# Output projection of a mixing stage as three passes over high and low halves, with the normed rows kept in device memory

## What was changed

The output projection's weights and each mixed tile are split into a high half (ScalarE copies to `F32R`) and a low half (VectorE subtracts), and each product becomes three passes. The split weights take the room of the normed rows, so each tile's rows are stored to device memory and loaded again at the start of the up projection, and the borrowed buffers move into a new tile `room` or into K and V. The memsets of K and V on POOL now wait for the flipped page mask (`c_flip`), because the mask is built in their memory.

```diff
-        wo, wq, wx, mkT, mv = (R[n] for n in ("w_out", "w_xq", "w_xo", "mkT", "mv"))
-        mix = s.sb("mix", [P, 2, KT, P])
+        wq, wx, mkT, mv = (R[n] for n in ("w_xq", "w_xo", "mkT", "mv"))
+        wo, wo_lo = s.sb_twin("wo", [P, KT, D])
+        wo_hi = s.sb("wo_hi", [P, KT, D], F32R)
+        mix, mix_lo = s.sb_twin("mix", [P, 2, KT, P])
+        mix_hi = s.sb("mix_hi", [P, 2, KT, P], F32R)
+        room = s.sb("room", [P, 6, KT * P])
+        hnb = s.sb("hnb", [P, KT, P])
...
-        xs = hn_all[:, :, PT * P:NPAD]
+        xs = room[:, 2].rearrange("p (k n) -> p k n", n=P)
...
-        row, cum, mb = (hn_all[0:NB, i, 0:W_S] for i in range(3))
+        row, cum = (K[0:NB].rearrange("b t c -> b (t c)")[:, i * W_S:i * W_S + W_S] for i in range(2))
+        mb = V[0:NB].rearrange("b t c -> b (t c)")[:, 0:W_S]
...
+        parts = [(slice(None), slice(k, k + 4), bass.ts(c, CHUNK)) for c in range(2) for k in range(0, KT, 4)]
...
+                def store_hn(t):
+                    vn.wait(sp, back(t), "hT2")
+                    sp.dma_start(A["hn"][tile(t)], hnb[:]).then_inc(c_hn, 16)
...
+                for n, part in enumerate(parts):
+                    sp.dma_start(wo[part], A["w_out"][part]).then_inc(c_wo[n], 16)
...
+                    if t and t != AT + 1:
+                        store_hn(t - 1)
...
+                vS.wait(sp, 0, "hT2")
+                sp.dma_start(A["hn"][PT], xs).then_inc(c_st_s, 16)
+                store_hn(N - 1)
                 sp.wait_ge(c_st, 16 * PT)
-                sp.wait_ge(c_st_s, 16)
+                sp.wait_ge(c_hn, 16 * PT)
+                sp.wait_ge(c_st_s, 32)
...
+                def split_mix(t):
+                    act.wait_ge(c_mix[t % 2], 16 * (t // 2 + 1))
+                    act.activation(mix_hi[:, t % 2], mix[:, t % 2], ACT.Copy).then_inc(c_mhi, 1)
...
+                split_mix(0)
+                for n, part in enumerate(parts):
+                    act.wait_ge(c_wo[n], 16)
+                    act.activation(wo_hi[part], wo[part], ACT.Copy).then_inc(c_whi, 1)
+                split_mix(1)
                 norm_mix(0)
                 norm_x1(0)
+                split_mix(2)
                 norm_mix(1)
                 copy_q(0)
...
                         norm_x1(t + 1)
+                    if ok(t + 3):
+                        split_mix(t + 3)
                     if 0 < t <= NB:
                         page_exp(t - 1)
...
+                pool.wait_ge(c_flip, 1)
                 pool.memset(K[:, NPG], 0.0)
...
+                def split_mix(t):
+                    dve.wait_ge(c_mhi, t + 1)
+                    dve.tensor_tensor(mix_lo[:, t % 2], mix[:, t % 2], mix_hi[:, t % 2].bitcast(F32), ALU.subtract
+                                      ).then_inc(c_mlo, 1)
...
                 def gain_next(t):
                     pb.wait(dve, back(t), "flip2")
-                    if t == 9:
-                        dve.wait_ge(rec.c_st, 16 * rec.STORES)
-                    vn.done(dve.tensor_tensor(hn_all[:, :, bass.ts(tile(t), P)], p_t[:], bcast(R["g_pre_ffn"][:], P),
-                                              ALU.mult), "hT2")
+                    wait(dve, c_hn, 16 * back(t))
+                    vn.done(dve.tensor_tensor(hnb[:], p_t[:], bcast(R["g_pre_ffn"][:], P), ALU.mult), "hT2")
...
+                split_mix(0)
+                for n, part in enumerate(parts):
+                    dve.wait_ge(c_whi, n + 1)
+                    dve.tensor_tensor(wo_lo[part], wo[part], wo_hi[part].bitcast(F32), ALU.subtract).then_inc(c_wlo, 1)
+                split_mix(1)
                 page_mask()
                 dve.wait_ge(c_w1, 16)
                 gain_mix(0)
                 residual(0)
                 scale_x1(0)
+                split_mix(2)
                 page_mask_copy()
                 dve.wait_ge(c_w2, 32)
                 gain_query(0)
...
                     copy_probs(t)
+                    if ok(t + 3):
+                        split_mix(t + 3)
...
                     if lo == 0:
-                        pe.wait_ge(c_mix[t % 2], 16 * (t // 2 + 1))
+                        pe.wait_ge(c_mlo, t + 1)
                         vf.wait(pe, t - 1, "gm")
                     for c, k in pieces[2 * lo:2 * hi]:
                         if t == 0 and k % 4 == 0:
-                            pe.wait_ge(c_wo[2 * c + k // 4], 16)
-                        last = pe.matmul(p_mix[:, c], mix[:, t % 2, k], wo[:, k, bass.ts(c, CHUNK)],
-                                         start=k == 0, stop=k == KT - 1)
+                            pe.wait_ge(c_wlo, 2 * c + k // 4 + 1)
+                        n = bass.ts(c, CHUNK)
+                        pe.matmul(p_mix[:, c], mix_hi[:, t % 2, k], wo_hi[:, k, n], start=k == 0, stop=False)
+                        pe.matmul(p_mix[:, c], mix_hi[:, t % 2, k], wo_lo[:, k, n], start=False, stop=False)
+                        last = pe.matmul(p_mix[:, c], mix_lo[:, t % 2, k], wo_hi[:, k, n], start=False, stop=k == KT - 1)
...
+        chunk_of = [max(c for c, (at, n) in enumerate(chunks) if at <= t * P) if t else 0 for t in range(NT)]
+        for c, (at, n) in enumerate(chunks):
+            chunk_of = [min(k, c) if t * P < at + n else k for t, k in enumerate(chunk_of)]
+        c_hn = s.sems("hn", NCH)
...
+                for t in range(NT):
+                    sp.dma_start(hn_all[:, :, bass.ts(t, P)], A["hn"][t]).then_inc(c_hn[chunk_of[t]], 16)
...
-                for at, n in chunks:
+                for c, (at, n) in enumerate(chunks):
+                    act.wait_ge(c_hn[c], 16 * chunk_of.count(c))
                     act.activation(hn_hi[:, :, at:at + n], hn_all[:, :, at:at + n],
                                    ACT.Copy).then_inc(c_hi, 1)
...
-        hn, hn_lo = keep.sb_twin("hn", [P, KT, NPAD])
-        for n, shape in (("w_out", [P, KT, D]), ("w_xq", [P, KT, 256]), ("w_xo", [P, 2, D]), ("g_post_mix", [P, D]),
+        for n, shape in (("w_xq", [P, KT, 256]), ("w_xo", [P, 2, D]), ("g_post_mix", [P, D]),
                          ("g_post_x", [P, D]), ("g_pre_x", [P, KT]), ("g_pre_ffn", [P, KT])):
             R[n] = wt.sb(n, shape, side="right")
-        stage_mix(nc, A, R, hn)
+        stage_mix(nc, A, R)
         wt.close()
+        hn, hn_lo = keep.sb_twin("hn", [P, KT, NPAD])
         stage_ffn_up(nc, A, hn, hn_lo)
```

More of the change, by code:

```diff
@@ L2128, in _, with stage_mix @@
                 outT(PT - 1)
-def stage_mix(nc, A, R, hn_all):
+def stage_mix(nc, A, R):
     with Scope(nc, "mc") as s:
         ident = R["masks"][:, M_ID]
-        wo, wq, wx, mkT, mv = (R[n] for n in ("w_out", "w_xq", "w_xo", "mkT", "mv"))
-        mix = s.sb("mix", [P, 2, KT, P])
+        wq, wx, mkT, mv = (R[n] for n in ("w_xq", "w_xo", "mkT", "mv"))
[5 more added lines that the diff above has]
+        hnb = s.sb("hnb", [P, KT, P])
         x = s.sb("x", [P, 3, D])
@@ L2173, in stage_mix @@
         Q = spare[:, 4:9].rearrange("p a b -> p (a b)")[:, 0:2 * NB * (NB * AH + AH)].rearrange("p (c z) -> p c z", c=2)
-        xs = hn_all[:, :, PT * P:NPAD]
+        xs = room[:, 2].rearrange("p (k n) -> p k n", n=P)
         flat = lambda ap: ap.rearrange("p k n -> p (k n)")
         ys, hs = flat(mix[:, 1]), flat(mix[:, 0])
-        rec = Recurrences(s, [hn_all[:, i, 9 * P:NPAD] for i in range(6)])
+        rec = Recurrences(s, [room[:, i] for i in range(6)])
         total_at = {0: 0, 1: 2, 2: 4, 3: 7, 4: 9, 5: 11, 6: 13}
[L2179 to L2182, removed]
+        od, og, on = (room[0:NB, 0, i * 256:i * 256 + 256].rearrange("b (h d) -> b h d", d=DD) for i in range(3))
+        yb, sq = room[0:NB, 1, 0:512], room[0:NB, 1, 512:768].rearrange("b (h d) -> b h d", d=DD)
+        z, sn = (room[0:NB, 2, i * 512:i * 512 + SH * SP] for i in range(2))
         ss = s.sb("ss", [NB, DH + 1])
@@ L2199, in stage_mix @@
         Kp, Vp = K[:, 0:NPG], V[:, 0:NPG, 0:AH * AD]
-        Vq = hn_all[:, :, (PT - 2) * P:PT * P]
+        Vq = room[:, 0:2].rearrange("p a (b c) -> p (a b) c", c=AH * AD)
         Es = qb[0:R_, :]
@@ L2215, in stage_mix @@
         pS = Steps(s.sem("pe_sample"), "half logits flip o xo flip2")
-        vS = Steps(s.sem("v_sample"), "Q mx E ET o gx x2 hn2")
+        vS = Steps(s.sem("v_sample"), "Q mx E ET o gx x2 hn2 hT2")
         aS = Steps(s.sem("a_sample"), "E s5 l5 r5 s6 l6 r6")
         c_sK, c_sV, c_sum_s, c_max_s, c_st_s = (s.sem(n) for n in ("Ks", "Vs", "sums", "maxs", "stores"))
+        c_whi, c_wlo, c_mhi, c_mlo, c_hn = (s.sem(n) for n in ("whi", "wlo", "mhi", "mlo", "hn"))
         c_ri, c_rv, c_ra, c_rp, c_rt = (s.sem(n) for n in ("rows_in", "rows", "rows_scale", "rows_flip", "rows_T"))
+        parts = [(slice(None), slice(k, k + 4), bass.ts(c, CHUNK)) for c in range(2) for k in range(0, KT, 4)]
         with nc.Block() as block:
@@ L2270, in _ @@
                 rec.load(sp, A)
-                sp.dma_start(og, A["tm"][PT, 0:NB, TM_DG:TM_DG + 256].rearrange("b (h d) -> b h d", d=DD)
```

(9 more changed lines are left out.)

## The program it belongs to

```python
mix = jnp.concatenate([o_a, o_b, o_c], axis=-1) @ P['w_out'][l]
x = x + rms_norm(mix, P['g_post_mix'][l])
hn = rms_norm(x, P['g_pre_x'][l])
q = (hn @ P['w_xq'][l]).reshape(b, t, X_HEADS, X_HEAD_DIM)
logits = jnp.einsum('bthd,bmhd->bhtm', q.astype(f32), mem_k.astype(f32)) * X_HEAD_DIM ** -0.5
o = jnp.einsum('bhtm,bmhd->bthd', jax.nn.softmax(logits, axis=-1), mem_v.astype(f32)).astype(x.dtype)
x = x + rms_norm(o.reshape(b, t, X_W) @ P['w_xo'][l], P['g_post_x'][l])
hn = rms_norm(x, P['g_pre_ffn'][l])
gate, ffn_buf = causal_conv(hn @ P['w_gate'][l], ffn_buf, P['ffn_conv_w'][l])
x = x + rms_norm((jax.nn.silu(gate) * (hn @ P['w_up'][l])) @ P['w_down'][l], P['g_post_ffn'][l])
```

## The kernel as it stood

| | before |
|---|---|
| median of 3 runs | 4142.58 us (4139.6 to 4143.28) |
| profiled execution, its own time | 4146.24 us |
| its span | 4144.1 us |
| mean granted TensorE clock | 0.943 |
| busy share of the span: PE, DVE, ACT, POOL | 92%, 47%, 41%, 16% |
| mixing stage, and the first product of the up projection | from about 2022 us; 2591.86 us |
| 2200 to 2300 us: PE, DVE, ACT, POOL busy | 99.44, 75.83, 30.49, 28.89 us |

### Profiler output for the unedited kernel

The page is one execution under the profiler, slowest core; times in us unless marked ns, Lnnn a source line. Parts: engine busy times, 40 slices in busy tenths (PEclk is TensorE's granted clock), DMA queues, the critical chain, the costliest instruction groups (busy, mean ns, idle before and its releaser), DMA issues. The chain is left out here.

```text
span 4144.1 us, 53976 instructions
## 1 busy us (share of the span) xinstructions
PE 3807.1 (92%) x20439; PEld 3243.0 (78%) x20439; DVE 1937.2 (47%) x3066; ACT 1691.0 (41%) x2923; POOL 654.3 (16%) x397
## 2 busy tenths in 40 slices
PE   8989999696888888699899996999999999799999
PEld 7879999443777777588655554999999999677777
DVE  3245551695888888698377544311211121321111
ACT  5531222594999999565332333111111111221111
POOL 0022121001444343000023001221112112000000
PEclk9999999776999999799999997999999999899999
DMA  3212124501111111410343321011111111332222
GB/s 117 91 51 75 71 97 160 142 8 43 40 37 35 49 35 34 128 51 27 128 133 117 113 82 55 22 63 42 42 63 42 42 57 48 127 115 80 86 76 65
DMA packets 200837, 299.17 MB, mean 72 GB/s; under 512 B 27804, under 2 KB 160596, under 8 KB 188220
## 3 DMA queue, kind: packets, MB, share of 16 engines
q1 hardware_dynamic: 198316, 296.69, 22.0%
q10 hardware_dynamic: 2336, 0.07, 0.0%
HBM read 193.96 MB, written 103.47 MB: 72 GB/s over the span
## 5 line engine op out<-in xcount | busy, mean ns | idle before, releaser
L1814 ACT ACTIVATE sn_junk<-sc_score,sl_nfb 128x640 bf16<-128x640 f32 (+12 forms) x416 | 577.0, 1389 | 1.5 <-DVE sl_nfb L1794 1.5
L3018 DVE TENSOR_SCALAR fu_acc<-fu_raw,fu_extra 128x2048 f32<-128x2048 f32 x22 | 28.3, 1286 | 741.6 <-ACT fu_up L2985 741.6
L156 PE MATMUL fu_p_g<-fu_hn_hi,fu_w_hi 128*128 128x412 f32 (+1 forms) x880 | 306.8, 349 | 20.4 <-POOL fu_w_lo L2972 20.4
L156 PE MATMUL fp_p_o<-fp_hn_hi,fp_w_hi 128*128 128x412 f32 (+1 forms) x840 | 295.0, 351 | 18.4 <-POOL fp_w_lo L498 18.4
L156 PE MATMUL fu_p_g<-fu_hn_hi,fu_w_lo 128*128 128x412 f32 (+1 forms) x880 | 309.0, 351 | 0.0
L156 PE MATMUL fu_p_u<-fu_hn_hi,fu_w_lo 128*128 128x412 f32 (+1 forms) x880 | 308.5, 351 | 0.0
L156 PE MATMUL fu_p_g<-all_hn_lo,fu_w_hi 128*128 128x412 f32 (+1 forms) x880 | 307.6, 350 | 0.0
L156 PE MATMUL fu_p_u<-all_hn_lo,fu_w_hi 128*128 128x412 f32 (+1 forms) x880 | 306.8, 349 | 0.0
L156 PE MATMUL fu_p_u<-fu_hn_hi,fu_w_hi 128*128 128x412 f32 (+1 forms) x880 | 306.0, 348 | 0.0
L3120 PE MATMUL fd_p_o<-fd_w_hi,fd_a_hi 128*128 128x512 f32 x680 | 272.7, 401 | 28.8 <-DVE fd_w_lo L3193 28.8
L156 PE MATMUL fp_p_o<-fp_hn_hi,fp_w_lo 128*128 128x412 f32 (+1 forms) x840 | 294.0, 350 | 0.0
(11 more groups left out here) (490 smaller groups left out, 8687.2 us busy)
## 6 DMA issues: line engine op xcount, KB each, us to landing
scratch_act<-fu_acc SPq DMA_DIRECT2D x22, 1088.0 KB, 4.9
fu_w<-in_w_gu SPq DMA_DIRECT2D x22, 1024.0 KB, 6.4
fd_a<-scratch_act SPq DMA_DIRECT2D x34, 640.0 KB, 4.6
scratch_conv<-fp_acc SPq DMA_DIRECT2D x14, 1028.0 KB, 3.9
scratch_halves<-fp_acc_lo SPq DMA_DIRECT2D x14, 1024.0 KB, 7.5
fp_w<-in_w_fm SPq DMA_DIRECT2D x21, 512.0 KB, 3.6
scratch_tm<-np_out SPq DMA_DIRECT2D x17, 524.0 KB, 2.7
np_x<-in_x SPq DMA_DIRECT2D x17, 512.0 KB, 3.9
```

Source lines behind the costliest of these rows:

```text
L156: last = pe.matmul(out, a, b, start=k == 0, stop=k == n - 1)
L1814: act.activation(self.junk[0:p, j % 2, 0:w], src, ACT.Sign, bias=self.nfb[0:p, n:n + 1].bitcast(F32), accum_out=self.cnt[0:p, n:n + 1]).th ...
L3018: dve.tensor_scalar(a, raw[:, 2:2 + SEQ], taps(i.t, 2), None, ALU.mult)
```

## On the chip

Run time went up by 1.5%.

The changed kernel takes 4207.36 us (median of 4 runs, 4201.65 to 4211.61) against 4142.93 us; the ratio is 1.0149 (95% interval 1.0136 to 1.0161), so it is 1.5% slower. The profiled execution of it spans 4199.6 us (4144.1 before), at a mean granted clock of 0.935 (0.943 before). It is the fastest of its four runs (4201.65 us), and the one before (4146.24 us) lies above its median, so the parts read from the two traces add up to 55.6 us and not to the 64.4 us between the medians.

A forecast was written before the change was run, and what follows sets the result against it. The prediction took TensorE to bound the mixing stage (busy 99.44 of 100 us), with ScalarE and VectorE newly waiting for tile loads. 20 + 13 - 16 + 6 gave plus 23 us: 4165 us, range 4135 to 4184.

The forecast's parts named there:

- PE's price of the passes: Output projection: three passes cost about 0.70 us against 0.89 for one fp32 product, saving 2.7 to 3 us per tile.
- Eight later iterations: Mixing stage, iterations without pages: gain about 2 us each, not all 2.7, minus 16 us.
- The page iterations: Mixing stage: late tile load and split delay the page product to about 2178; about 3 us more, times 7, plus 20.
- Iteration 8: Mixing stage: no term of its own beside seven page iterations and eight later ones without pages.
- the other side: Mixing stage: early loads or slack let page iterations gain 2 us each too; minus 13, 4130 us; faster 0.17.
- The start: Start of mixing stage: both engines wait for tile 2's load before norms, gain and 3.7 us of query products; plus 13.
- The end: Start of up projection: last store, reload of four tiles and their split before the first product cost about 6 us.

## Review

### Why the direction was right and the size wrong

The main cause, shown by two runs that each take away one of its two conditions: in the page iterations the in-order ScalarE waits for a tile load that is issued behind eight page loads (6.45 us in the iteration read here), with the page exponential queued behind that wait, so PE idles. With the splits moved behind that work the kernel took 4139.95 us, with only the load issued ahead of the page loads 4145.29 us, against 4207.36 us for the change as made, and the kernel before took 4142.93 to 4145.75 us. The prediction named this cause and forecast slower, 4165 us with a range to 4184; the measured 4207.36 us lies above it. The steps that failed are sizes: the price of a page iteration, which left out what the wait does to the product behind it, and iteration 8, which the sum left out. In the traces the forecast of +23 us missed by 33: 19 us in the page iterations, 9.5 us in iteration 8 and 4.5 us at the start.

- **PE's price of the passes: right.** Three passes were put at 0.70 us instead of 0.89. They start 0.22 to 0.23 us apart. Eight later iterations were to gain 2 us each, 16 in all; iterations 9 to 13 gain 2.0 us each (10.2 in all), and the three behind them about 4 us together.
- **The page iterations: right mechanism, half the size.** The forecast let the tile land 4.8 us after its issue, put the split and the exponential behind that and so started the page product 3.7 us later, for +3 us an iteration and +20 in all; measured 5.6 each, +39.0. The step that failed took the page product at its old length. In the iteration read here PE idles 4.94 us ahead of it, the granted clock is at 0.50 when it starts, and it takes 5.89 us instead of 4.07: 1.8 us. All eight page products together are 15.3 us longer. The load also landed after 5.7 us, not 4.8: 0.9 us. In the kernel that keeps fp32 products and only stores and reloads the rows it took 5.5 us, so most of this comes without the splits, with a 512 KB store now issued right behind it. With the 3 forecast these make 5.7.
- **Iteration 8: missed.** The sum has seven page iterations at +3 and eight later ones, without pages, at -2, and iteration 8 is in neither, though it has a page product too; the sum of the other side, with 16 us for the page iterations at 2 each, does count it. No page loads are issued ahead of its tile load, but that load stands behind the stores of the recurrences and six small loads and lands about 20 us after the previous store, and PE waits 9.89 us for the exponential: +9.5. This was readable in the order of SyncE's program, two of the six loads being moved there by the change. With the splits moved back the iteration takes 28.8 us.
- **The start: right mechanism, +17.5 for a forecast of +13.** The forecast was that the norms, the gain and 3.7 us of query products wait for tile 2, whose load comes when it did. The page loads, and the load of tile 2 behind them, come 3.9 us later (2054.98 instead of 2051.07), as they now wait for the memset and so for the flipped mask, which stands behind the splits of the weights on VectorE; and the query products, behind a wait of 13.61 us, take 5.30 us instead of 3.73. Without any splits, but with the mask and the buffers as changed, the start cost nothing. Taking the wait for tile 2 off the norms gained only 1.7 us at the first store, since TensorE then waited 7.29 us for the low half of tile 2 and the norm for the split of tile 3. One wait was in the forecast; others of the same kind stood behind it.
- **The end: right, somewhat high.** About 6 us were put on the store, the reload and the split. With the rows through memory alone this stretch grew by 3.9 us and the whole kernel by a ratio of 1.0013, so the 9 MB more in each direction are no main cause. In the changed kernel the stretch grew by 4.0 us, and the gains of the last three iterations make up for it.
- **The other side named in the prediction**, page iterations that gain 2 us as well and about 4130 us, is right in direction once the wait is gone, but not in size: with the splits moved back a page iteration takes 30.8 us instead of 31.8, and the kernel 4139.95 us, 0.16% under before. PE's saving of 2.7 us per iteration arrives there as 1.0 us; iterations 1 to 13 together gain about 19 us, and the start of the stage still takes 10.8 of them.

The Trainium skill, "TensorE: Matmul & The Clock Gate", section "HAM oscillation — how this bites in real kernels", describes a loop in which each wait for a transfer drops the clock, so that the products behind it start at the half clock. This trace agrees: the wait of 4.94 us is followed by a granted clock of 0.50 and a product that is 1.8 us longer, and all eight page products of the changed kernel, each behind a wait of 3.8 to 9.9 us, take 5.7 to 6.3 us. The page's section on the gap between matmuls ("Wait — 56ns, not 53.3ns?") gives 215.7 ns for 512 columns at the full clock, where this trace has 0.22 to 0.23 us.

Not shown: the clock's share of the loss was read from the trace and not isolated by a run. The splits on ScalarE and VectorE were only moved together; that ScalarE's is the one that holds the page product is read from the trace. How the start's 17.5 us divide between the weights, tile 2 and tile 3 is open; that the splits bring them, and not the moved buffers, is shown.

### What to carry to other kernels

When work is added to an in-order engine, price not only the work but the wait that comes with it: write down when its input lands, counted from the issue in the queue's own order, and what stands behind it on that engine. If the input comes late, issue its load first or put the consumer last; either alone gave back the whole loss here. A wait that makes TensorE idle can cost more than its length: here each wait of 3.8 to 9.9 us was followed by a product that took 1.7 to 2.3 us longer, its first part at the lower clock. And one should walk through the odd iterations too, where the queue has other transfers to issue.

### What the runs showed of the hardware

- After an idle time of 3.8 to 9.9 us the page product took 5.7 to 6.3 us, in all eight iterations that have one, instead of 4.07. Shorter gaps went both ways: a wait of 1.75 us ahead of the transposes in front of it, in the kernel with the load issued earlier, left it at 4.07 us, while in iteration 3 of the kernel with the splits moved a wait of 1.87 us in that place was followed by 5.75 us at a granted clock of 0.55 to 0.59.
- Behind a wait of 7.29 us the passes of 512 columns started 0.43 us apart at a granted clock of 0.50, and 0.23 us apart once it was back at 1.00.
- A split of 128 x 1,024 takes 1.06 us on ScalarE and 1.2 us on VectorE, and in the page iterations the two hardly showed in the time once their input had landed (217.7 us for seven iterations with the splits ahead of the page work, 215.9 behind it).
- 9 MB of stores and 9 MB of reloads changed none of the iterations 1 to 13 of the mixing stage by more than 0.1 us; the reload was felt only ahead of the first product of the next stage.
